# Second feed-forward on six PSUM banks, and two small sums moved inside projection units

## The diff under test

In `ffn_b` the second sum is made after two blocks of the fifth unit, units from the fifth on use banks 0 to 5 in turn, and the wait for the earlier stage stands after the sixth unit; ScalarE negates high tiles earlier at the start of the stage, and in `mix_b` it negates the first two whole tiles of the feed-forward between its squares. In `rwkv_b` the variance sum is made after two blocks of the key unit, and for the first pair the sum of squared keys is made after three blocks of the value unit.

```diff
--- before.py
+++ after.py
@@ -2097,21 +2097,27 @@
                     whole("w", p, lr[0:64, p % 2, :], wa[0:64, :], lr_made)
                     whole("a", p, lr[64:128, p % 2, :], wa[64:128, :], lr_made)
 
+                def variance(k):
+                    if k == 1 and p >= 2:
+                        pe.wait_ge(ysq_made, p - 1)
+                        pe.wait_ge(xt_made, 6 * p)
+                        whole("var", p - 2, bones[:, :], yq[:, :], var_made)
+
+                def key_norm():
+                    pe.wait_ge(sq_made, p + 1)
+                    if p:
+                        pe.wait_ge(cx_kept, 5 * p)
+                    whole("ssq", p, bones[:, :], e0, ssq_made)
+
                 if p:
                     decays()
-                if p >= 2:
-                    pe.wait_ge(ysq_made, p - 1)
-                    pe.wait_ge(xt_made, 6 * p)
-                    whole("var", p - 2, bones[:, :], yq[:, :], var_made)
-                ws.project(pe, claim("k", p), hh, hl)
+                ws.project(pe, claim("k", p), hh, hl, between=variance)
                 if p == 0:
                     decays()
                 ws.project(pe, claim("r", p), hh, hl)
-                pe.wait_ge(sq_made, p + 1)
                 if p:
-                    pe.wait_ge(cx_kept, 5 * p)
-                whole("ssq", p, bones[:, :], e0, ssq_made)
-                ws.project(pe, claim("v", p), hh, hl)
+                    key_norm()
+                ws.project(pe, claim("v", p), hh, hl, between=lambda k: key_norm() if p == 0 and k == 2 else None)
                 if p == 0:
                     pe.wait_ge(gd_made, 2)
                 out = claim("g", p)
@@ -2626,8 +2632,9 @@
                     nxt.first_pieces(st, nxt.head)
             for k in range(KD):
                 edge.act_square(st, k, run.x[:, k, :], 1)
+                if k in (3, 5):
+                    nxt.first_pieces(st, nxt.head + (k - 1) // 2)
             edge.act_ready(st)
-            nxt.first_pieces(st, nxt.head + 2)
             edge.act_rstd(st, 1)
             st.settle()
             sc.leave(act)
@@ -2718,7 +2725,7 @@
             st = Steps(act, own_a)
             sc.enter(act)
             for j in range(KF):
-                ws.high(st, 2 * j + 2)
+                ws.high(st, max(2 * j + 2, 6 + 3 * j // 2))
                 act.wait_ge(conv_made, 2 * j + 1)
                 c = conv[:, (2 * j) % 4, :]
                 st.settle()
@@ -2735,15 +2742,22 @@
 
         @block.tensor
         def _(pe):
+            def second_sum(k):
+                if k == 1:
+                    edge.pe_sum(pe, 1)
+
             ws.project_group(pe, [banks[n][:, :] for n in range(4)], hh, hl, edge)
-            edge.pe_sum(pe, 1)
+            ws.project(pe, banks[4][:, :], hh, hl, between=second_sum)
+            ws.project(pe, banks[5][:, :], hh, hl)
             sc.enter(pe)
-            for n in range(4, 2 * KF):
-                pe.wait_ge(a_free, n - 3)
-                ws.project(pe, banks[n % 4][:, :], hh, hl)
+            for n in range(6, 2 * KF):
+                pe.wait_ge(a_free, n - 5)
+                ws.project(pe, banks[n % 6][:, :], hh, hl)
             for m in range(KD):
                 if m >= 2:
                     pe.wait_ge(z_made, m - 1)
+                else:
+                    pe.wait_ge(a_free, 2 * KF - 3 + m)
                 for part, k0 in enumerate(range(0, KF, KD)):
                     ready = (lambda k: pe.wait_ge(lo_made, k + 1)) if m == 0 else None
                     ws.project(pe, banks[4 + m % 2][:, :], yh, yl, k0=k0, first=part == 0, last=part == 2, ready=ready)
@@ -2774,7 +2788,7 @@
             for n in range(2 * KF):
                 b = n % 4
                 dve.wait_ge(*ws.done(n + 1))
-                do(dve.tensor_tensor(a_in[:, b, 2:S + 2], banks[n % 4][:, :], run.rstd[:, :], ALU.mult), (a_free, n + 1))
+                do(dve.tensor_tensor(a_in[:, b, 2:S + 2], banks[n % 6][:, :], run.rstd[:, :], ALU.mult), (a_free, n + 1))
                 do(dve.tensor_scalar(conv[:, b, :], a_in[:, b, 0:S], col("conv0", n), None, ALU.mult))
                 for j in (1, 2):
                     do(dve.scalar_tensor_tensor(out=conv[:, b, :], in0=a_in[:, b, j:j + S], scalar=col(f"conv{j}", n),
```

## The program it belongs to

```python
def hybrid_layer(x, ...):                       # twice
    h = rmsnorm(x, norm_mix_pre)
    ...                                         # attention, rwkv7_time_mix, gates
    x = x + rmsnorm(mixed @ w_out, norm_mix_post)
    h = rmsnorm(x, norm_ffn_pre)
    u = causal_dwconv(h @ w_up, conv_w, conv_b)  # width 3, 2 * 2816 columns
    ua, ub = _split(u, (FFN_DIM, FFN_DIM))
    x = x + rmsnorm((jax.nn.gelu(ua) * ub) @ w_down, norm_ffn_post)
    ...

def rwkv7_time_mix(z, ...):
    ...                                         # r, k, v, decay, iclr, g
    kk = heads(k * k_k)
    kk = kk / jnp.maximum(jnp.sqrt(jnp.sum(kk * kk, axis=-1, keepdims=True)), 1e-12)
    y = rwkv7_scan(rh, heads(decay), kh, vh, -kk, kk * ah)
    mean = jnp.mean(y, axis=-1, keepdims=True)
    var = jnp.mean(jnp.square(y - mean), axis=-1, keepdims=True)
    y = ((y - mean) * lax.rsqrt(var + GN_EPS)).reshape(B, S, RW_DIM) * gn_w + gn_b
    ...
```

## The kernel as it stood

| what | value |
|---|---|
| time, median of 3 | 4025.53 us (4025.15 to 4035.08) |
| profiled execution, its own time | 4022.55 us |
| its span, clock | 4020.7 us, 0.983 |
| TensorE busy | 3828.7 us, 95% |
| VectorE, ScalarE, GpSimd busy | 50%, 42%, 20% |
| matmuls from 2400 to 2500 us (feed-forward, clock 1.00, DMA share 0.94) | 443 in 100.00 us busy, 0.226 us each |
| matmuls from 2300 to 2400 us (clock 0.98, DMA share 0.80) | 409 in 94.93 us busy |

### One profiled run, no edit

How to read it: one execution, slowest core, us unless ns; L and a number is a source line. 1 busy time by engine, 2 the same in 40 slices (tenths; PEclk the granted TensorE clock), 3 DMA queues, 4 the chain that set the end, 5 groups by cost and what they waited for, 6 DMA issues and landing times.

```text
span 4020.7 us, 69661 instructions
## 1 busy us (share of the span) xinstructions
PE 3828.7 (95%) x28924; PEld 3104.3 (77%) x28924; DVE 2018.9 (50%) x3578; ACT 1699.8 (42%) x2505; POOL 801.1 (20%) x1120
## 2 busy tenths in 40 slices
PE   8989999998999989999999999998999999999997
PEld 5777788777788877878887778876778788778885
DVE  4585641248553137356663476225545665356604
ACT  4475332347533237354553322235644444332223
POOL 1112222211222221200001222221120000222221
PEclk9999999999999999999999999999999999999999
DMA  9946999984699974823334789986573222779996
GB/s 312 230 100 151 281 235 189 247 202 100 151 207 195 189 166 101 194 64 69 69 65 106 162 189 195 191 180 146 111 179 69 64 57 56 156 160 192 194 190 143
DMA packets 191755, 628.97 MB, mean 156 GB/s; under 512 B 22993, under 2 KB 28369, under 8 KB 191057
## 3 DMA queue, kind: packets, MB, share of 16 engines
q0 software_dynamic: 160704, 549.53, 63.2%
q1 hardware_dynamic: 28176, 70.79, 5.1%
q10 hardware_dynamic: 2560, 4.20, 0.4%
HBM read 612.89 MB, written 2.10 MB: 153 GB/s over the span
## 4 chain that ended last, share of the span: by engine, by line
PE 52%; DVE 5%; ACT 2%; DMA 2%; issue 1%; SPq 0%; DVEq 0%; POOL 0%; ACTq 0%
PE bank L229 13%; PE bank L231 12%; PE bank L230 12%; PE bank L2086 5%; PE bank L2049 1%; PE bank L1772 1%; PE bank L2075 1%; PE bank L1754 1%; DVE rw_z L2511 1%; PE bank L1745 1%; ACT gate L2246 1%; DVE x L398 1%; DMA at_sw<-at_raw 1%; PE bank L2063 1%; DVE h_lo L427 0%
## 5 line engine op out<-in xcount | busy, mean ns | idle before, releaser
L229 PE MATMUL bank<-h_hi,w_hi 128*128 128x512 f32 x2608 | 1066.0, 409 | 39.0 <-DMA w_lo<-in_b_wup 10.8
L231 PE MATMUL bank<-h_hi,w_lo 128*128 128x512 f32 x2608 | 1024.4, 393 | 0.0
L230 PE MATMUL bank<-h_lo,w_hi 128*128 128x512 f32 x2608 | 1023.9, 393 | 0.0
L162 ACT ACTIVATE w_lo<-w_hi 128x1024 fp32r<-128x1024 f32 (+2 forms) x558 | 557.4, 1003 | 1006.1 <-DMA w_hi<-in_a_wgv 290.7
L229 PEld LDWEIGHTS bank<-h_hi,w_hi 128*128 128x128 f32 x2608 | 495.3, 190 | 170.1 <-issue 58.4
L230 PEld LDWEIGHTS bank<-h_lo,w_hi 128*128 128x128 f32 x2608 | 495.1, 190 | 106.9 <-issue 11.0
L231 PEld LDWEIGHTS bank<-h_hi,w_lo 128*128 128x128 f32 x2608 | 494.0, 189 | 106.9
L2246 ACT ACTIVATE gate<-bank 128x512 f32<-128x512 f32 x96 | 57.4, 597 | 269.6 <-PE bank L2086 269.3
L229 PE MATMUL bank<-fa_y_hi,w_hi 128*128 128x512 f32 x352 | 137.1, 390 | 0.4 <-DMA w_lo<-in_a_wd 0.4
L229 PE MATMUL bank<-fb_y_hi,w_hi 128*128 128x512 f32 x352 | 137.1, 390 | 0.3 <-DMA w_lo<-in_b_wd 0.3
L230 PE MATMUL bank<-fb_y_lo,w_hi 128*128 128x512 f32 x352 | 137.0, 389 | 0.0
(11 more groups left out here) (465 smaller groups left out, 7525.0 us busy)
## 6 DMA issues: line engine op xcount, KB each, us to landing
w_hi<-in_a_wgv POOLq DMA_DIRECT2D x80, 512.0 KB, 5.2
w_lo<-in_a_wgv POOLq DMA_DIRECT2D x80, 512.0 KB, 7.5
w_hi<-in_b_wup POOLq DMA_DIRECT2D x80, 512.0 KB, 5.1
w_lo<-in_b_wup POOLq DMA_DIRECT2D x80, 512.0 KB, 7.2
w_hi<-in_a_wh POOLq DMA_DIRECT2D x48, 512.0 KB, 5.0
w_lo<-in_a_wh POOLq DMA_DIRECT2D x48, 512.0 KB, 5.6
w_hi<-in_b_wrkv POOLq DMA_DIRECT2D x48, 512.0 KB, 4.3
w_lo<-in_b_wrkv POOLq DMA_DIRECT2D x48, 512.0 KB, 5.6
```

The costliest lines, as they stand in the source:

```text
L162: st.do(st.eng.activation(self.lo[:, s], self.hi[:, s].bitcast(F32), ACT.Copy, scale=-1.0), (self.neg_made, n + 1))
L229: pe.matmul(out, self.hi[:, a], hh[:, k0 + k, :], start=first and k == 0, stop=False)
L230: pe.matmul(out, self.hi[:, a], hl[:, k0 + k, :], start=False, stop=False)
L231: mm = pe.matmul(out, self.lo[:, a], hh[:, k0 + k, :], start=False, stop=last and k == ks - 1)
```

## On the chip

Change in run time: -0.47%.

| | before | changed |
|---|---|---|
| time, median | 4027.18 us (4 runs, 4025.15 to 4035.08) | 4007.02 us (4 runs, 4001.99 to 4011.54) |
| ratio, 95% interval | | 0.9953 (0.9942 to 0.9965) |
| profiled execution, its span | 4022.55, 4020.7 us | 4008.03, 4006.2 us |
| TensorE busy | 3828.7 us | 3825.7 us |

The change makes the kernel 0.47% faster, 14 to 23 us by the interval. TensorE does the same work, so the time came out of gaps and out of stretches at the lower clock.

A forecast was written before the change was run, and what follows sets the result against it. TensorE (95% busy) was taken to bound the kernel, so time comes only from its gaps: 9 + 6 + 3 = 18 us, less a little for gaps reopening, gives 4009 us, range 3999 to 4020.

The forecast's parts named there:

- About 9 us in the feed-forward: Start of the second feed-forward: earlier negations and the hidden sum save 4 to 5 us per layer, 9 in all.
- how much sooner the first negation comes: Second feed-forward's first weight tile: negated between the squares, it should finish about 3 us sooner.
- The idle time ahead of the fifth unit: Second feed-forward, after the grouped units: TensorE still idles roughly 1.7 us until the reloaded tile lands near 2312.5.
- 7 us over the work in the other layer: Second feed-forward before the change, from the sum's start: about 6.8 us over the work, 7 in the other layer.
- The sum hides behind the fifth unit: Second feed-forward: the column sum hides behind the fifth unit, counted within the 4 to 5 us per layer.
- Six banks keep VectorE's later start off TensorE: Second feed-forward: VectorE starts about 2.5 us later without delaying TensorE, catching up at 2.8 to 3.8 us per unit against 5.4.
- The first pair of heads brings 3 us per layer, as its sum of squared keys moves into the value unit: Recurrence: three value-unit blocks (2 us) cover the first key's wait; 3 us per layer, 6 in all.
- 3 of 4.5 us from the variance sum: Recurrence: 1.4 us of matmuls now precede waits of at most 0.6 us each, saving 3 of 4.5 us.
- The ring may starve so that the gain is given back: Weight ring starves; each of four stretches loses its gain and 2 us more: about 4033 us; slower given 0.03.

## Review

### Why the prediction was right, and which of its terms were not

The prediction was 4009 us (3999 to 4020) and the time 4007.0 us. The direction and the main mechanism were right. That the total came so close is in part luck, since terms that were too small and one that was far too large cancelled: 9 us for the feed-forward, 6 for the first pairs and 3 for the variance sums were forecast, and 12.1, 0.5 and 5.2 us were measured in the profiles. (Measured is the time between the starts of the same two matmuls, counted in order of issue, around the place in question, both layers together; such a piece is called a stretch.)

**The main cause** is that ScalarE negates weight tiles earlier at the start of the second feed-forward. Each weight tile needs a load, a negation on ScalarE and an accumulating load, and TensorE waited for the last. With the two negations that the change put between the squares moved back behind them, all else as changed, the kernel took 4020.8 us, and the two starts of the feed-forward 327.6 us instead of 314.2 (326.3 before the change). With the old pace of negations inside the stage alone put back it took 4031.9 us, and TensorE stood 7.90 us before the seventh unit. Both are needed, and neither gains anything without the other.

- *About 9 us in the feed-forward*: the mechanism was right, the size too small; 12.1 us. The mis-sized term is how much sooner the first negation comes: about 3 us was forecast and 4.6 us measured in each layer, because it passed a load of a table on ScalarE (1.28 us) besides four squares about 0.8 us apart. The fifth unit started 4.5 and 4.7 us sooner. The other 3 us came between the fifth and the seventh unit, where the second wait (1.43 and 2.31 us) and the slow clock went altogether. The idle time ahead of the fifth unit was foreseen as 1.7 us and was 1.88 and 1.54, which fits only by chance, since the grouped units ahead of it ended 1.0 and 1.2 us sooner than before. That is no gain by itself: with the first key sum put back they ended as late as in the kernel before (31.4 and 29.5 us after the start of the stretch), and the fifth unit still started after 32.6 and 30.4 us, as in the changed kernel (32.7 and 30.4), behind a shorter wait. It is the landing of the tile that sets the start.
- *7 us over the work in the other layer*: read a little low. Its waits were 3.38 and 2.31 us and the two units took 1.85 us more than at the full pace, 7.5 us.
- *The sum hides behind the fifth unit*: this was counted as part of the gain, and it is none. TensorE has 1.9 and 1.5 us to wait for weights there in any case, and the sum's 1.7 us fill it if they come first. With the sum ahead of the unit the two starts took 312.0 us, 2.3 less; the total (4007.7 us) does not tell the two apart.
- *Six banks keep VectorE's later start off TensorE*: right. With four banks and the sum ahead TensorE waited about 2.5 us for VectorE in each layer, and the kernel took 4012.0 us.
- *The first pair of heads brings 3 us per layer, as its sum of squared keys moves into the value unit*: this step failed. The wait for that key sum fell from 5.5 to 1.1 us, but TensorE only came earlier to products whose inputs are set by another chain, and waited there: the waits at the products rose from 11.4 to 15.0 us. The chain starts at ScalarE's square of the key, goes through the root and the copies, and holds a negation for which ScalarE stood idle 4.44 and 3.83 us until a weight tile landed. From that square to the first inverse product it took 20.3 and 19.1 us before and 19.6 and 19.0 us after (1712.92 to 1733.22, 2992.42 to 3011.47, 1715.22 to 1734.80, 2984.14 to 3003.11). With the key sum alone put back ahead of the value unit the kernel's ratio to before is the same, 0.9953, and the first pairs take 178.3 us, not more than 180.5. With that negation moved behind the copies they take 176.0 us. The prediction had seen that one input of the products, the tile `rw_at`, is ready only at 1720.9 us, and stopped there: it did not follow ScalarE.
- *3 of 4.5 us from the variance sum*: mis-sized. With it put back alone the later pairs take 869.5 us, with the change 864.5, about 5 us, and the total is 4014.5 us. All of the wait was won, as nothing behind it reopened. Why it is a little more than the list of waits counts, no run shows.
- *The ring may starve so that the gain is given back*: it did not. DMA moved 205 GB/s from 2320 to 2340 us where it had moved 170, and TensorE was busy all of these 20 us.

The Trainium skill's page "DMA: Bandwidth & Descriptors", section "Anatomy of one DMA — SWDGE (gpsimd) path", fits about 2.0 us plus the bytes at 436 GB/s for one load issued by GpSimd; an estimate by that page is 3.2 us for these 512 KB. The runs differ: the page of the profile has 5.1 us for the high and 7.3 us for the accumulating load of this stage, several being in flight, and from the issue of the first tile's accumulating load to the start of the fifth unit it was 5.7 us. Here the measured times decide. A load of that length follows every negation, so a negation that came 4.6 us sooner let TensorE start as much sooner.

### What to carry to other kernels

When a stage starts with a wait for a resource, find the instruction that releases it and what stands ahead of it on its engine; moving that instruction was worth 13.4 us here in the two stage starts, while hiding the sum behind a unit cost 2.3 us of it, and every later release must move as well, or the next unit waits instead. A gap that TensorE has anyway is the place for small work: hide a sum behind a unit only if nothing else holds the engine there. Before counting a removed wait as gain, follow the chain that set it to the next places where the engine meets it: where two engines run in step, an early arrival only waits further on.

### What the runs showed of the hardware

- TensorE's clock after a wait is not a function of the wait alone. A wait of 2.61 us in the first layer was followed by matmuls 0.43 us apart, the lower of the two levels (1.2 GHz); 2.90 us in the second layer by matmuls at full speed; waits of 2.6 us at the same place, in both layers of the kernel with the key sum put back, by no slow stretch; and a wait of 2.00 us at 3003.11 us in the changed kernel by a slow stretch, though the same product after 1.08 us before had none. Such a stretch cost 1.4 us here, and 2.5 us behind the wait of 6.18 us in the kernel whose first two negations stand behind the squares again, as much as many of the waits in question. The Trainium skill's page "TensorE: Matmul & The Clock Gate", section "Wait — 56ns, not 53.3ns?", has 426.7 and 215.7 ns from start to start for 512 columns at the two levels; the trace agrees with the first (0.43 us) and shows 0.226 us for the second in this kernel.
- Untouched code varied more than most of the effects under study. Its first 7,200 matmuls took 1629.7 to 1637.8 us in nine profiles, so that a gain of 4.5 us in one stretch was not seen in the total; the untouched stretch between 2181 and 2279 us, in contrast, repeated to 0.1 us in all profiles but that of before.
